# A two-layer diffusion step: adaLN rows from raw weight blocks spread over the stages, norms applied per feature, a narrow stationary router, and probabilities divided before a plain turn

**Trace summary.** How to read it: one execution, slowest core, us unless ns; L and a number is a source line. 1 busy time by engine, 2 the same in 40 slices (tenths; PEclk the granted TensorE clock), 3 DMA queues, 4 the chain that set the end, 5 groups by cost and what they waited for, 6 DMA issues and landing times.

```text
span 2023.6 us, 26720 instructions
## 1 busy us (share of the span) xinstructions
PE 1800.2 (89%) x9765; PEld 1375.9 (68%) x9766; DVE 1231.9 (61%) x1430; ACT 1074.8 (53%) x1451; POOL 162.5 (8%) x262
## 2 busy tenths in 40 slices
PE   4868888889999989999799999999898989899890
PEld 2546676668888868767676656667676767677670
DVE  3764556653434252484446556578787878788783
ACT  3755543533332233463245545567676777677771
POOL 3010010030000040160010000000000000000002
PEclk9879997989999979999589999999999999999995
DMA  8946650158443445321168777799999989899883
GB/s 271 324 176 227 220 195 13 40 170 301 125 121 119 125 115 138 106 71 57 69 219 234 234 228 239 230 312 334 330 336 323 338 310 364 308 348 326 315 296 108
DMA packets 204805, 440.91 MB, mean 218 GB/s; under 512 B 16648, under 2 KB 36160, under 8 KB 204672
## 3 DMA queue, kind: packets, MB, share of 16 engines
q1 hardware_dynamic: 188928, 394.31, 58.4%
q0 software_dynamic: 15744, 44.73, 6.9%
HBM read 413.69 MB, written 25.30 MB: 217 GB/s over the span
## 4 chain that ended last, share of the span: by engine, by line
PE 74%; DVE 11%; ACT 7%; issue 4%; DMA 3%; POOL 0%; SPq 0%; ACTq 0%; DVEq 0%; POOLq 0%
PE ps L519 22%; PE ps L520 20%; PE ps L521 20%; PE ps L1224 3%; DMA rawb<-in_mod_w 2%; DVE wlo L469 2%; DVE wlo L492 2%; ACT whi L464 2%; ACT whi L488 2%; PE ps L968 1%; PE ps L1242 1%; PE ps L1187 1%; DVE h L1758 1%; PE ps L834 1%; DVE h L1764 1%
## 5 line engine op out<-in xcount | busy, mean ns | idle before, releaser
L469 DVE TENSOR_TENSOR wlo<-rawb,whi 128x1024 fp32r<-128x1024 f32 x224 | 269.6, 1223 | 346.6 <-ACT whi L464 345.5
L492 DVE TENSOR_TENSOR wlo<-rawb,whi 128x1024 fp32r<-128x1024 f32 x288 | 348.1, 1223 | 163.5 <-ACT whi L488 161.7
L464 ACT ACTIVATE whi<-rawb 128x1024 fp32r<-128x1024 f32 x224 | 232.1, 1056 | 350.2 <-PE ps L521 316.7
L488 ACT ACTIVATE whi<-rawb 128x1024 fp32r<-128x1024 f32 x288 | 303.9, 1061 | 154.3 <-PE ps L521 77.4
L492 DVE TENSOR_TENSOR wlo<-rawx,whi 128x1024 fp32r<-128x1024 f32 x240 | 289.5, 1223 | 89.9 <-ACT whi L488 88.7
L519 PE MATMUL ps<-whi,eT_hi 128*128 128x512 f32 (+1 forms) x768 | 311.2, 405 | 36.5 <-issue 27.3
L488 ACT ACTIVATE whi<-rawx 128x1024 fp32r<-128x1024 f32 x240 | 252.6, 1061 | 109.7 <-PE ps L521 52.3
L520 PE MATMUL ps<-wlo,eT_hi 128*128 128x512 f32 (+1 forms) x768 | 293.6, 382 | 0.0
L521 PE MATMUL ps<-whi,eT_lo 128*128 128x512 f32 (+1 forms) x768 | 292.4, 381 | 0.0
L519 PE MATMUL ps<-whi,hT_hi 128*128 128x512 f32 (+1 forms) x672 | 261.3, 389 | 17.1 <-DVE wlo L469 17.1
L521 PE MATMUL ps<-whi,hT_lo 128*128 128x512 f32 (+1 forms) x672 | 257.2, 383 | 0.0
(11 more groups left out here) (304 smaller groups left out, 2167.4 us busy)
## 6 DMA issues: line engine op xcount, KB each, us to landing
rawb<-in_od_moe_w_gu SPq DMA_DIRECT2D x192, 512.0 KB, 5.5
rawx<-in_od_moe_w_gu SPq DMA_DIRECT2D x160, 512.0 KB, 5.8
rawb<-in_mod_w SPq DMA_DIRECT2D x96, 512.0 KB, 5.3
rawb<-in_od_moe_w_down SPq DMA_DIRECT2D x96, 512.0 KB, 5.1
rawx<-in_od_moe_w_down SPq DMA_DIRECT2D x80, 512.0 KB, 4.9
rawb<-in_ev_ffn_w_gu SPq DMA_DIRECT2D x44, 512.0 KB, 3.7
rawb<-in_od_w_qkv SPq DMA_DIRECT2D x24, 512.0 KB, 3.7
rawb<-in_ev_w_in SPq DMA_DIRECT2D x22, 512.0 KB, 3.7
```

The lines of the kernel that those rows point to most:

```text
L464: nc.scalar.activation(whi[:, r, :], rawb[:, s, :], ACT.Copy).then_inc(hi_done, 1)
L469: nc.vector.tensor_tensor(wlo[:, r, :], rawb[:, s, :], whi[:, r, :].bitcast(F32), ALU.subtract).then_inc(lo_done, 1)
L488: nc.scalar.activation(whi[:, moe_slot(i), :], moe_raw(j), ACT.Copy).then_inc(hi_done, 1)
L492: nc.vector.tensor_tensor(wlo[:, moe_slot(i), :], moe_raw(i % EB), whi[:, moe_slot(i), :].bitcast(F32), ALU.subtract).then_inc(lo_done, 1)
```

**Starting point.**

| | us |
|---|---|
| time, median of 3 (lowest to highest) | 2025.83 (2024.74 to 2027.09) |
| profiled execution, its own time | 2025.68 |
| its span | 2023.6 |
| PE busy | 1800.2 (89%) |
| VectorE busy | 1231.9 (61%) |
| ScalarE busy | 1074.8 (53%) |
| GpSimd busy | 162.5 (8%) |

**Reference program.**

```python
def _rmsnorm(x, g):
    xf = x.astype(jnp.float32)
    y = xf * lax.rsqrt(jnp.mean(xf * xf, axis=-1, keepdims=True) + EPS)
    return (y * g.astype(jnp.float32)).astype(x.dtype)

def _adaln(cvec, w, b):
    m = (jax.nn.silu(cvec) @ w + b).reshape(-1, 1, 6 * D_MODEL)
    return jnp.split(m, 6, axis=-1)

def _modulate(h, shift, scale):
    return h * (1 + scale) + shift
...
    for i in range(DEPTH):
        j = i // 2
        mp = _adaln(c_ctx, mod_w[i], mod_b[i])
        ms = _adaln(c, mod_w[i], mod_b[i])
        hp = _modulate(_rmsnorm(xp, norm1_g[i]), mp[0], mp[1])
        hs = _modulate(_rmsnorm(xs, norm1_g[i]), ms[0], ms[1])
...
        xp = xp + mp[2] * op
        xs = xs + ms[2] * os_
        hp = _modulate(_rmsnorm(xp, norm2_g[i]), mp[3], mp[4])
        hs = _modulate(_rmsnorm(xs, norm2_g[i]), ms[3], ms[4])
...
        xp = xp + mp[5] * fp
        xs = xs + ms[5] * fs
```

**Change tried.** The adaLN weights are no longer split. A block is now 128 rows of the weight by 1024 columns, contiguous; TensorE multiplies it raw in float32, four products of 256 columns with 32 stationary columns each, into four groups of 32 partitions of one PSUM bank. Sixteen blocks (shift and scale of norm 0) come first, 24 stand behind blocks of the first projection, 24 in the first attention and 32 in the second. Shift and scale rows are copied out, turned to one value per feature and partition, and get bias and gain there; gate rows get their bias by a product and are spread as before. A norm turns x by a product with the identity scaled by one over the root, and applies scale and shift to the turned features: VectorE for the prompt tile, ScalarE for the sample tiles. The router takes its weight as 32 stationary columns in float32 over 384 moving ones; the rows that the experts gather are turned back from the features. In attention VectorE divides the probabilities in place, and the turn is a plain transpose. PSUM banks and the places of preparing k and q move with it.

```diff
+NQ = 12
+GATES = (2, 5, 8, 11)
+
+
+def ahead_of(qi):
+    return sum(q not in GATES for q in range(qi))
+
+
+MODS_BEHIND, _m = {}, 2 * KD
+for _b in range(IN_BLOCKS):
+    _n = min(2 if _b < 4 else 1, 5 * KD - _m)
+    MODS_BEHIND[_b] = list(range(_m, _m + _n))
+    _m += _n
+assert _m == 5 * KD
+ENDS_BEHIND = {ms[-1] // KD: b for b, ms in MODS_BEHIND.items() if ms and ms[-1] % KD == KD - 1}
+MODS_AT = [{}, {}]
+for _lay, _m, _n in ((0, 0, 3), (0, 4, 3), (0, 9, 3), (1, 0, 2), (1, 5, 2), (1, 11, 2), (1, 17, 2)):
+    _q = 5 + sum(len(v) for a in MODS_AT for v in a.values()) // KD
+    for _j in range(0, KD, _n):
+        MODS_AT[_lay][_m + _j // _n] = list(range(_q * KD + _j, _q * KD + min(_j + _n, KD)))
+assert sum(len(v) for a in MODS_AT for v in a.values()) == (NQ - 5) * KD
+
+RING = [("m", i) for i in range(2 * KD)]
+for _b in range(IN_BLOCKS):
+    RING += [("w", _b)] + [("m", i) for i in MODS_BEHIND[_b]]
+RING += [("w", B_OUT0 + i) for i in range(HL)] + [("m", i) for i in range(5 * KD, 8 * KD)]
+RING += [("w", b) for b in range(B_OUT0 + HL, B_OUT1 + HL)] + [("m", i) for i in range(8 * KD, NQ * KD)]
+RING += [("w", b) for b in range(B_OUT1 + HL, B_MOE)]
+AT = {entry: p for p, entry in enumerate(RING)}
+assert len(AT) == len(RING) == B_MOE + NQ * KD
 DR = 7
...
+            def mod_block(i):
+
+                qi, k = divmod(i, KD)
+                p = AT["m", i]
+                gate_row = qi in GATES and k == KD - 1
+                pe.wait_ge(w_loaded[p % RAW], 16 * (p // RAW + 1))
+                if k == 0 and qi >= 5:
+                    pe.wait_ge(mq_ev, qi)
+                    pe.wait_ge(mc_v, ahead_of(qi))
+                elif k == 0 and qi >= 2:
+                    pe.wait_ge(mq_ev, qi - 1)
+                if i == 2 * KD:
+                    pe.wait_ge(nv1, KD)
+                raw, bank = mod_raw(i), mod_bank(qi)
+                for g in range(4):
+                    mm = nc.tensor.matmul(ps[32 * g:32 * (g + 1), bank, 0:2 * P], cs[:, k, :], raw[:, 2 * P * g:2 * P * (g + 1)],
+                                          start=(k == 0), stop=(k == KD - 1 and not gate_row))
+                if gate_row:
+                    for g in range(4):
+                        row = ident[0:4 * NQ, 4 * qi + g:4 * qi + g + 1].to_broadcast([4 * NQ, 32])
+                        mm = nc.tensor.matmul(ps[32 * g:32 * (g + 1), bank, 0:2 * P], row, bgate[:, :], start=False, stop=True)
+                mm.then_inc(mod_used, 1)
...
+            def mod_turn(qi):
+
+                pe.wait_ge(mq_ev, qi + 1)
+                if ahead_of(qi):
+                    pe.wait_ge(mc_v, ahead_of(qi))
+                for j in range(2):
+                    mm = nc.tensor.transpose(ps[:, mod_bank(qi), (2 + j) * P:(3 + j) * P], mqs[:, P * j:P * (j + 1)], ident)
+                mm.then_inc(mt_ps, 1)
+
+            def gate_rows(gi, p0):
+
+                for p in (p0, p0 + 1):
+                    half, kind = divmod(p, 2)
+                    if p >= 2:
+                        pe.wait_ge(gate_ev, 4 * gi + p - 1)
+                    for c in range(2):
+                        g = 2 * half + c
+                        mm = nc.tensor.matmul(ps[:, gate_bank(gi, p), 2 * P * c:2 * P * (c + 1)],
+                                              ident[:, 32 * g + kind:32 * g + kind + 1].to_broadcast([P, P]),
+                                              mqg[:, gi % 2, :], start=True, stop=True)
+                    mm.then_inc(gate_ps, 1)
+
+            def norm(n):
 
                 for t in range(T):
-                    ready(t)
-                    for kh in range(2):
-                        for k in range(4):
-                            mm = nc.tensor.transpose(ps[:, 2 * t + kh, k * P:(k + 1) * P],
-                                                     src(t, 4 * kh + k), ident)
-                        mm.then_inc(tin_ps, 1)
-
-            def norm(n, turn):
-                norm_bc(n)
-                turn_in(turn, lambda t, k: h[:, t, k * P:(k + 1) * P], lambda t: pe.wait_ge(h_rows, T * n + t + 1))
-                norm_gate(n, turn)
-
-            def mod1(b):
-
-                c, i = b // SB, b % SB
-                pe.wait_ge(lo_done, N_MOD1[b] + 1 + RAW)
-                if i == 0 and c >= MOD_EARLY + 2:
-                    pe.wait_ge(mod_ev, MOD_STEP + MOD_CH + c - 1)
-                elif i == 0 and c >= MOD_EARLY:
-                    pe.wait_ge(gate_ev, 1)
-                for kk in range(2):
-                    k = 2 * i + kk
-                    nc.tensor.matmul(ps[:, mod_bank(c), :], cs4[:, 4 * k:4 * k + P], wblk(whi, N_MOD1[b], 512)[:, kk, :],
-                                     start=(k == 0), stop=False)
-                    mm = nc.tensor.matmul(ps[:, mod_bank(c), :], cs4[:, 4 * k:4 * k + P],
-                                          wblk(wlo, N_MOD1[b], 512)[:, kk, :], start=False, stop=(k == KD - 1))
-                mm.then_inc(pe_used, 1)
-
-            def dense(ch, base, gates=None, before_last=None, ready=None):
+                    pe.wait_ge(ndg, T * n + t + 1)
+                    if t:
+                        pe.wait_ge(mc_v, 2 * (n + 1))
+                    for k in range(KD):
+                        own, both = normed_at(k)
+                        out = own if t == 0 else both[:, (t - 1) * P:t * P]
+                        mm = nc.tensor.matmul(out, x[:, t, k * P:(k + 1) * P], dgx[:, t, :], start=True, stop=True)
+                        if t == 2:
+                            mm.then_inc(nt2_ps, 1)
+                    if t == 0:
+                        mm.then_inc(nt_ps, 1)
+
...
-                            mm = nc.tensor.matmul(ps[:, 2 + u, c * P:(c + 1) * P],
-                                                  s_p[:, m % SLOTS[lay], u, c * P:(c + 1) * P], dg[:, m % 3, u, :],
-                                                  start=True, stop=True)
+                            mm = nc.tensor.transpose(ps[:, 2 + u, c * P:(c + 1) * P],
+                                                     s_p[:, m % SLOTS[lay], u, c * P:(c + 1) * P], ident)
...
+                    for i in MODS_AT[lay].get(m, ()):
+                        mod_block(i)
+                    for i in MODS_AT[lay].get(m - 1, ()):
+                        if i % KD == KD - 1 and i // KD not in GATES:
+                            mod_turn(i // KD)
...
+            pe.wait_ge(cs_ready, 1)
+            for i in range(2 * KD):
+                mod_block(i)
+                if i == KD + 1:
+                    mod_turn(0)
+            mod_turn(1)
+            norm(0)
+            dense(IN_CH, 0, ready=normed(0))
...
+            pe.wait_ge(wr_in, 16)
+            for rnd in range(2):
+                for g in range(4):
+                    k = 4 * rnd + g
+                    pe.wait_ge(nv0, KD * 3 + k + 1)
+                    pe.wait_ge(nv1, KD * 3 + k + 1)
+                    mm = nc.tensor.matmul(ps[32 * g:32 * (g + 1), 4, 0:T * P], wr[:, k, :], vT[:, k, :], start=(rnd == 0),
+                                          stop=(rnd == 1))
+            mm.then_inc(lgT_ps, 1)
+
+            def rows_back(t, bank):
+                for half in range(2):
+                    for c in range(4):
+                        mm = nc.tensor.transpose(ps[:, bank + half, c * P:(c + 1) * P], vT[:, 4 * half + c, t * P:(t + 1) * P],
+                                                 ident)
+                    mm.then_inc(hb_ps, 1)
+
+            rows_back(0, 2)
+            pe.wait_ge(lgT_ev, 1)
             for t in range(T):
-                for k in range(KD):
-                    mm = mm3(ps[:, t, 0:E], hT_hi[:, k, t * P:(t + 1) * P], hT_lo[:, k, t * P:(t + 1) * P],
-                             wr_hi[:, k, :], wr_lo[:, k, :], k == 0, k == KD - 1)
-                mm.then_inc(lo_ps, 1)
+                mm = nc.tensor.matmul(ps[:, 5, t * E:(t + 1) * E], lgT[:, t * P:(t + 1) * P], cst("fold"), start=True, stop=True)
+            mm.then_inc(lo_ps, 1)
+            rows_back(1, 6)
+            gate_rows(3, 0)
+            pe.wait_ge(h_rows, 1)
...
+            def normed(n):
+
+                def high(k):
+                    act.wait_ge(nv1, KD * n + k + 1)
+                    act.wait_ge(nv0, KD * n + k + 1)
+                    nc.scalar.activation(hT_hi[:, k, :], vT[:, k, :], ACT.Copy).then_inc(nhi, 1)
+
+                act.wait_ge(mc_v, 2 * (n + 1))
+                for k in range(KD):
+                    act.wait_ge(nt2_ps, KD * n + (k | 1) + 1)
+                    nc.scalar.activation(vT[:, k, P:T * P], normed_at(k)[1], ACT.Identity, scale=scale_col(n, 1, k),
+                                         bias=shift_col(n, 1, k)).then_inc(nv1, 1)
+                    if k and n < 3:
+                        high(k - 1)
+                if n < 3:
+                    high(KD - 1)
+
+            def mod_rows(qi):
+
+                act.wait_ge(mod_used, KD * (qi + 1))
+                if qi in GATES:
```

(191 more changed lines are left out.)

534 lines of the change are left out of this document (208 added, 326 removed).

**After the run.** The edit saved 6.0% of the run time.

The changed kernel takes 1904.3 us (median of 4, 1903.4 to 1908.6) against 2026.5 us for the kernel before on the same chip: ratio 0.940, 95% interval 0.939 to 0.942, 122 us less. Its profiled execution spans 1902.7 us, 120.9 less than before.

The account below looks back on a forecast made before the run. The prediction took the start as bound by transfers and TensorE as nearly full in the attentions. It summed 2025.8 - 89 (start) - 14 (waits) + 6 (blocks) - 36 (norms, router) + 1 (division) = 1894, expecting 1892 us, between 1858 and 1925.

Parts of the forecast that it names:

- The start: Before the first projection: bound by transfers; with 16 blocks to land, not 56, projection begins near 52 us, not 141.4: minus 89.
- fewer blocks behind the projection: First projection: TensorE does 24 blocks there and not 40; counted within the plus 6 for all 80 blocks.
- wait less for low halves: First projection: VectorE no longer converts blocks, so most of TensorE's 16.5 us wait for weight halves goes: minus 14.
- The price of a raw block: TensorE: 67 ns per 128 columns makes 0.53 us a block, 43 us for 80 against 37 for 40 old: plus 6.
- The blocks in the attentions: Two attentions: the other 56 blocks move there, where TensorE was nearly full, so they cost time; counted within plus 6.
- the new division: Attention: dividing the probabilities lengthens VectorE's step by a few tenths of a us, under a lag: plus 1.
- The norms and the router: Three later norms lose VectorE row passes and second row products: minus 20 at norm 3 with router, minus 8 at each other.
- The way named for a slower end: Raw float32 products four times slower, 2.1 us a block, starve the attentions; norms gain nothing: about 2055 us, called very unlikely.

**Why the prediction was right.**

The time, 1904.3 us, lies in the range of 1858 to 1925, 12 us above the forecast of 1892. The main cause of the 122 us is that the adaLN weights no longer stand, split in halves, where they were paid in full: 56 blocks ahead of the first norm and 40 behind the first projection. In the traces the first projection begins 82.3 us sooner and is 43.6 us shorter, together 125.9; everything behind it gives back 5.0 in sum. With 56 raw blocks put ahead of the norm again and the rest as changed, the kernel took 1943.2 us: the place of those 40 blocks alone is worth 38.9 us, since their transfers move the start by 54.4 and the first projection gives 16.1 back.

The rest of the gain at the head came with raw blocks, the new norm and the move of the other 40, and no run parts these. With 56 blocks ahead in both kernels, the projection began at 113.5 and not 141.4 us; of these 27.9 us about half was the blocks' own passage (the last was used at 104.3, where its high half was ready at 118.8 before), the other half the shorter way from it through the norm, 9.2 us in place of 22.6. With no block behind it the projection took 96.2 and not 155.9 us. The 24 raw blocks that stand there in the changed kernel cost it 16.1 us, 0.67 each; at that price 40 raw ones would have cost 27 (an estimate), so about 33 of those 59.7 us came with leaving out the split and 27 with the move.

- The start, forecast as 89 us less from bytes over the traced rate, measured 82.3. The sixteenth block's products ended at 38.5 us, near the 40 forecast. What held the first projection until 59.1 was a store of zero rows for a position bias, queued by GpSimd behind the constants and small loads, issued at 40.5 and landed at 55.8 us. The kernel waits for it before it applies the norm, though the store's source lies behind the new feature tile, in memory that the projection's result is the first to take; whether the wait could stand later was not tried. Storing it first began the projection 12.4 us sooner, yet gained 4.8 us in all: the next weight blocks were then the wait.
- That TensorE would do fewer blocks behind the projection and wait less for low halves, forecast as 38 us less (14 of waits, 24 of products): 43.6. The wait of 16.5 us went.
- The price of a raw block, forecast as 0.53 us: 0.53 us in the second attention (1.07 us for two) at a clock near full. The figure was right by luck. It took 67 ns from a group with 48 records as the price of a product, while a float32 product leaves two records, so the group holds 24 products of 133 ns each, and these went to two groups of 64 columns in turn. At that price four products of 256 columns would be twice 0.53 us; four column groups in place of two halve it. In the kernel with 56 blocks ahead, the same products over two groups in turn took 0.96 us a block and not 0.53, and that kernel became 18.5 us slower.
- The blocks in the attentions and the new division, forecast as 30 and 1 us more: together 16.4 more in the two attentions. Here steps of the prediction were wrong, and their errors cancel in part. It called the division and the plain turn worth plus 1 us, looking only at VectorE. With the product turn put back the kernel took 1917.3 us: the turn gave 13.0 us back, 11.2 of it in the attentions, since a float32 transpose is one record where a product is two. It also charged each block in full, while part of a block's products fills waits: made twice, the 56 blocks lengthened the attentions by 17.2 us and not by 30. And it had no wait for the blocks themselves: TensorE stood 7.5 us in the first attention and 4.6 in the second for a raw block whose slot in the ring VectorE freed late. By these figures 30 - 12.8 - 11.2 + 12.1 makes 18 (an estimate), near the 16.4. No run takes the 12.1 us away.
- The norms and the router, forecast as 8, 8 and 20 us less: 5.4, 3.7 and 18.0. The vector passes went, but at norm 2 the first product starts 3.0 us after the rows are ready, and its 24 float32 products (48 records) take 7.3 us, at a granted clock that is 0.71 on average from 616.2 to 627.4 us, partly at the lower level of 1.2 GHz, after TensorE stood idle for about 11 us. (In the same stage of the kernel before, 730.2 to 745.2 us, it was 0.50.) The last square also starts 1.3 us after its rows and not at once, because ScalarE must first take the root of an earlier tile, whose mean VectorE makes only behind the row updates and a weight block.
- Not in the sum: the gate rows. They used to be spread inside the norms, and are now 15.1 us of products (L847), a quarter of it in each output projection, in the feed-forward and in the routing. The first three stages grew by 4.6, 1.8 and 5.5 us. That the gate products are the cause was not tested.

Terms as measured: -82.3 - 43.6 + 16.4 - 27.1 + 11.9, and 3.9 in the retention, the second projection and the experts, make the 120.8 of the spans (rounded). The sum was off by only 11 us because its misses had both signs: the projection and the attentions came out 20 us better than forecast, the start, the norms and the terms that it left out 31 us worse. That part is luck. The way named for a slower end, raw products four times dearer (2.1 us a block), did not come near: a block took 0.53 us.

**What to carry to other kernels.**

A weight that is multiplied by two vectors only is worth neither splitting nor an early place: load just what the next stage needs and let the rest ride in stages where the transfers are idle, even if TensorE is nearly full there. Then look at who frees the slots that these loads go to: here an engine busy with the attention freed them late, and TensorE stood 12.1 us. When a step moves between engines, price what it takes off the fullest engine first: the scaling that leaves a product turns it into a transpose. After a large gain at the head, look for what the old length of the head was hiding, such as small loads queued ahead of a store that something now waits for.

**What the runs showed of the hardware.**

- A float32 product leaves two records, a float32 transpose one: 12 records in 1.60 us for six products, 6 in 0.88 us for six transposes, at the same shapes. The Trainium skill, "FP8 and Floating Point Precision", TensorE Precision Notes, speaks of four passes for true FP32. The trace agrees: a float32 product of 256 moving columns with 128 stationary ones took 0.47 us (15.1 us for 32 gate products), where an fp32r product of 512 columns took 0.23 us, about a quarter of the time per column.
- Products with 32 stationary columns overlap when they go to four different column groups: 67 ns a record of 256 columns (1.07 us for 16), against 120 ns when two groups are used in turn and 236 ns for a record with 128 stationary columns. The Trainium skill, "TensorEngine Tiling (Array Packing)", Performance Considerations, gives 32 columns as fourfold column tiling. The trace comes near it, a factor of 3.5 with four groups; with two groups in turn it is 2.0.
- 512 KB blocks moved at 387 GB/s when their slots came free right after TensorE's reads, at 381 in pieces of half the length, and at 325 in the kernel before, which split every block on two engines first. That the later release of the slots made the difference was not tried alone.
